# Values of 16 of 22 feature blocks with x1's parts as the fixed operand, and weight loads without a limit on blocks under way

### What does this kernel compute?

```python
D_MODEL, SEQ, D_FF, CONV_WIDTH = 1024, 512, 2816, 3
# ... stick-breaking and forgetting attention, gates, projection: mix
x = layer_norm(DEEPNORM_ALPHA * x + mix, ln1_g[l], ln1_b[l])          # called x1 here
u = jnp.einsum('bsd,df->bsf', x, w_up[l])
u_gate, u_val = jnp.split(u, 2, axis=-1)
a = jax.nn.gelu(causal_depthwise_conv(u_gate, w_conv[l], b_conv[l]), approximate=False) * u_val
ffn = jnp.einsum('bsf,fd->bsd', a, w_down[l])
x = layer_norm(DEEPNORM_ALPHA * x + ffn, ln2_g[l], ln2_b[l])
```

### What does the change do?

For feature blocks 0 to 15 the values are formed in two groups of eight blocks. A block of the stream is then 128 rows of w_up by the 1024 value columns of a group ("rows"); it is split into high and low parts like a down block, and x1's two parts are the fixed operand. The 64 rows of high-part sums and the 64 rows of low-part sums are copied from PSUM, and eight small float32 products with a stacked identity add them and turn them back to features by tokens (`fold_group`). Blocks 16 to 21 keep the old form. Seven places hold high parts (three of them where the attention's tiles were), GpSimd forms the low parts of the rows blocks and of six down blocks, the order of the stream is new, four down products are left for the end in place of six, and the wait on the block four places ahead is gone. The diff, cut to its core:

```diff
 MAIN = SEQ // N_CORES
 HALO = CONV_WIDTH - 1
 NQ = HALO + MAIN
-LAG = 4
-A_SLOTS = 7
-LAG_END = 6
+A_SLOTS = 8
+G_SLOTS = 10
+GROUP = 8
+N_ROWS = 2 * GROUP
+DOWNS = {f: [f - GROUP] for f in range(GROUP, 2 * GROUP)}
+DOWNS.update({16: [8, 9], 17: [10, 11], 18: [12, 13], 19: [14, 15], 20: [16], 21: [17]})
+END_DOWNS = ((18, 19), (20, 21))
 
 
 N_F = KB
...
 N_OUT = N_OF["out", 0]
 N_FFN = len(ORDER)
 
-FFN = []
-for _f in range(FB):
-    FFN += [("gate", _f), ("val", _f)]
-    if LAG <= _f < FB - LAG_END + LAG:
-        FFN.append(("down", _f - LAG))
-FFN += [("down", _f) for _f in range(FB - LAG_END, FB)]
+FFN = [("gate", 0)]
+for _f in range(1, FB):
+    FFN.append(("gate", _f))
+    if _f < GROUP:
+        FFN.append(("rows", _f - 1))
+    if _f == GROUP - 1:
+        FFN.append(("rows", _f))
+    if GROUP <= _f < 2 * GROUP:
+        FFN.append(("rows", _f))
+    if _f >= N_ROWS:
+        FFN.append(("val", _f))
+    FFN += [("down", _d) for _d in DOWNS.get(_f, ())]
+FFN += [("down", _f) for _pair in END_DOWNS for _f in _pair]
 N_UP = {block: N_FFN + i for i, block in enumerate(FFN)}
 N_BLOCKS = N_FFN + len(FFN)
 RING = 22
-IN_FLIGHT = 4
 X_SLOTS, H_SLOTS = 8, 2
 SLOTS = RING + X_SLOTS + H_SLOTS
...
+HI_SLOTS, LATE_HI_SLOTS = 4, 3
+
+EARLY_HIGHS = [("rows", r) for r in range(GROUP - 1)]
+HIGHS = {5: [("rows", 7)], 6: [("rows", 8)]}
+HIGHS.update({f: [("rows", f + 2), ("down", f - 7)] for f in range(7, 14)})
+HIGHS.update({14: [("down", 7)], 15: [("down", 8), ("down", 9)], 16: [("down", 10), ("down", 11)],
+              17: [("down", 12), ("down", 13)], 18: [("down", 14), ("down", 15)], 19: [("down", 16)],
+              20: [("down", 17), ("down", 18)], 21: [("down", 19), ("down", 20), ("down", 21)]})
+POOL_DOWNS = (9, 11, 13, 15, 17, 19)
+ACTIVATES = {f: [f - GROUP] for f in range(GROUP, 2 * GROUP)}
+ACTIVATES.update({16: [8, 9, 10], 17: [11, 12, 13], 18: [14, 15, 16], 19: [17], 20: [18], 21: [19, 20, 21]})
+LOWS = {7: [0], 8: [1], 9: [2], 10: [3], 11: [4], 12: [5], 13: [6], 14: [7], 15: [8], 16: [10], 17: [12], 18: [14],
+        19: [16], 20: [18]}
+END_LOWS = (20, 21)
...
 HALF = D_MODEL // len(OUT_BANKS)
 
 START_FILL, NORM_FILL, FILL_BANK = 10, 15, 0
-GATE_BANK, VAL_BANK, DOWN_BANK = 0, 2, 4
+GATE_BANK, ROWS_BANK, DOWN_BANK, FOLD_BANK = 0, 2, 4, 6
+VAL_BANKS = (2, 3, 6)
 
 
 def layer(nc, xT, x_own, x_rows, w_stream, cols, rows, ident_in, masks, out):
...
                 elif SLOT[n] >= RING:
 
                     used(sp, n_key(UNITS - 1))
-                if n >= RING:
-
-                    arrived(sp, n - IN_FLIGHT)
                 sp.dma_start(raw(n), w_stream[n, :, :]).then_inc(raw_in[SLOT[n]], 16)
 
             for k in range(KB):
...
         @block.gpsimd
         def _(pool):
 
-            for j, n in enumerate(SPLIT[:SPLIT_INDEX[N_UP["down", 0]]]):
-                pool.wait_ge(hi_ready, j + 1)
+            for n in POOL_LOWS:
+                pool.wait_ge(hi_ready, SPLIT_INDEX[n] + 1)
                 if n == N_F:
-                    w = w_hi[:, j % HI_SLOTS, :]
+                    w = high_of(n)
                     nc.gpsimd.tensor_tensor(f_columns(w, 1), f_columns(raw(n), 1), plain(f_columns(w, 0)),
                                             ALU.subtract).then_inc(lo_ready, 1)
                     continue
-                nc.gpsimd.tensor_tensor(low(n), raw(n), plain(w_hi[:, j % HI_SLOTS, :]),
+                nc.gpsimd.tensor_tensor(low(n), raw(n), plain(high_of(n)),
                                         ALU.subtract).then_inc(lo_ready, 1)
 
         @block.scalar
...
             turned_copy(UNITS - 1)
 
             table(SET_LN_EXP)
+            for block_ in EARLY_HIGHS:
+                high(N_UP[block_])
 
             act.wait_ge(r_aggred, 1)
             nc.scalar.activation(r_log[0:NQ], r_mv[0:NQ, 1:2], ACT.Ln, bias=ln_eps[0:NQ]).then_inc(r_logged, 1)
@@ -509,6 +577,18 @@
             nc.scalar.activation(r_0[0:NQ], r_log[0:NQ], ACT.Exp, scale=-0.5).then_inc(r_rooted, 1)
 
             table(SET_GELU)
+
+            for h in range(2):
+                ks = slice(4 * h, 4 * h + 4)
+                act.wait_ge(x1_ready, 4 * h + 4)
+                nc.scalar.activation(x1_parts[:, ks, 0:MAIN], x1T[:, ks, HALO:NQ], ACT.Copy).then_inc(x1_high, 1)
+
+            def rows_copy(g):
+
+                act.wait_ge(rows_half, g + 1)
+                if g > 0:
+                    act.wait_ge(folded, g)
+                nc.scalar.activation(row_values[:, 0:512], bank(ROWS_BANK), ACT.Copy).then_inc(rows_out[0], 1)
 
             for f in range(FB):
                 used(act, N_UP["gate", f])
@@ -517,14 +597,14 @@
                                      scale=col[:, COL_CW + CONV_WIDTH * f + 2:COL_CW + CONV_WIDTH * f + 3]
                                      ).then_inc(cv_biased, 1)
                 act.wait_ge(cv_done, f + 1)
-                if f >= 2:
-
-                    act.wait_ge(act_ready, f - 1)
-                nc.scalar.activation(gelu[:, f % 2, :], conv[:, f % 2, :], ACT.Gelu).then_inc(gelu_done, 1)
-                if f >= LAG - 1:
-                    high(N_UP["down", f - LAG + 1])
-            for f in range(FB - LAG + 1, FB):
-                high(N_UP["down", f])
+                if f >= G_SLOTS:
+
+                    act.wait_ge(act_ready, f - G_SLOTS + 1)
+                nc.scalar.activation(gelu[:, f % G_SLOTS, :], conv[:, f % 2, :], ACT.Gelu).then_inc(gelu_done, 1)
+                if f % GROUP == GROUP - 1 and f < N_ROWS:
+                    rows_copy(f // GROUP)
+                for block_ in HIGHS.get(f, ()):
+                    high(N_UP[block_])
             table(SET_LN_EXP)
 
 
...
                 nc.vector.scalar_tensor_tensor(x1T[:, k, :], four(X1_BANK + k // 4)[:, k % 4, :],
                                                col[:, COL_LN_G + k:COL_LN_G + k + 1], bias_kept[:, k, :],
                                                ALU.mult, ALU.add).then_inc(x1_ready, 1)
+
+            def x1_low(h):
+
+                ks = slice(4 * h, 4 * h + 4)
+                dve.wait_ge(x1_high, h + 1)
+                nc.vector.tensor_tensor(x1_parts[:, ks, MAIN:2 * MAIN], x1T[:, ks, HALO:NQ], plain(x1_parts[:, ks, 0:MAIN]),
+                                        ALU.subtract).then_inc(x1_split, 1)
+
+            def rows_copy(g):
+
+                used(dve, N_UP["rows", GROUP * (g + 1) - 1])
+                if g > 0:
+                    dve.wait_ge(folded, g)
+                nc.vector.tensor_copy(row_values[:, 512:1024], bank(ROWS_BANK + 1)).then_inc(rows_out[1], 1)
+
+            dve.wait_ge(x1_ready, KB)
+            x1_low(0)
+
             def down_low(f):
 
                 n = N_UP["down", f]
                 dve.wait_ge(hi_ready, SPLIT_INDEX[n] + 1)
-                nc.vector.tensor_tensor(low(n), raw(n), plain(w_hi[:, SPLIT_INDEX[n] % HI_SLOTS, :]),
+                nc.vector.tensor_tensor(low(n), raw(n), plain(high_of(n)),
                                         ALU.subtract).then_inc(down_lo_ready, 1)
 
             def activate(f):
 
                 j = f % 2
                 dve.wait_ge(gelu_done, f + 1)
-                used(dve, N_UP["val", f])
-                nc.vector.tensor_tensor(a_raw[:, j, :], bank(VAL_BANK + j)[:, 0:MAIN], gelu[:, j, :],
+                if f < N_ROWS:
+                    dve.wait_ge(folded, f // GROUP + 1)
+                    values = bank(FOLD_BANK + f // GROUP)[:, MAIN * (f % GROUP):MAIN * (f % GROUP + 1)]
+                else:
+                    used(dve, N_UP["val", f])
+                    values = bank(VAL_BANKS[(f - N_ROWS) % 3])[:, 0:MAIN]
+                nc.vector.tensor_tensor(a_raw[:, j, :], values, gelu[:, f % G_SLOTS, :],
                                         ALU.mult).then_inc(act_ready, 1)
                 dve.wait_ge(act_ready, f + 1)
                 if f >= A_SLOTS:
@@ -794,13 +898,16 @@
                     dve.wait_ge(before, f + 1)
                     nc.vector.scalar_tensor_tensor(conv[:, j, :], bank(GATE_BANK + j)[:, tap:tap + MAIN], col[:, c:c + 1],
                                                    conv[:, j, :], ALU.mult, ALU.add).then_inc(after, 1)
-                if f > 0:
-                    activate(f - 1)
-                if f >= LAG - 1:
-                    down_low(f - LAG + 1)
-            activate(FB - 1)
-            for f in range(FB - LAG + 1, FB):
-                down_low(f)
+                if f == 0:
+                    x1_low(1)
+                for d in ACTIVATES.get(f, ()):
+                    activate(d)
+                if f % GROUP == GROUP - 1 and f < N_ROWS:
+                    rows_copy(f // GROUP)
+                for d in LOWS.get(f, ()):
+                    down_low(d)
+            for d in END_LOWS:
+                down_low(d)
 
             m = slice(0, MAIN)
             for h in range(2):
...
                     last = block_product(bank(GATE_BANK + f % 2)[:, 0:NQ], raw(n)[:, P * k:P * (k + 1)], x1T[:, k, :], k == 0, k == KB - 1)
```

(113 more changed lines are left out.)

### What did one profiled run look like?

The page is one execution under the profiler, slowest core; times in us unless marked ns, Lnnn a source line. Parts: engine busy times, 40 slices in busy tenths (PEclk is TensorE's granted clock), DMA queues, the critical chain, the costliest instruction groups (busy, mean ns, idle before and its releaser), DMA issues.

```text
span 271.2 us, 7599 instructions; the slowest of 8 cores (263.2 to 271.2 us)
## 1 busy us (share of the span) xinstructions
PE 249.4 (92%) x3224; PEld 195.6 (72%) x3225; DVE 175.0 (65%) x368; ACT 111.6 (41%) x173; POOL 41.4 (15%) x21
## 2 busy tenths in 40 slices
PE   8999999998999999999998599888999999999560
PEld 3788888787777888788887433587988888888340
DVE  1327962588879879797687901754466666667565
ACT  3427421134662573553257400333244443444361
POOL 0557945500033006003000000000000000000000
PEclk9999999999999999999999999996888888888775
DMA  6999999999995494948668999999999998993001
GB/s 160 292 293 333 336 342 298 247 339 297 333 315 153 169 269 162 306 176 254 198 194 224 293 275 308 251 274 347 330 319 334 330 338 297 301 369 128 1 2 39
DMA packets 20169, 69.35 MB, mean 256 GB/s; under 512 B 2273, under 2 KB 2529, under 8 KB 20135
## 3 DMA queue, kind: packets, MB, share of 16 engines
q1 hardware_dynamic: 20135, 68.86, 80.8%
HBM read 68.58 MB, written 0.26 MB: 254 GB/s over the span
## 4 chain that ended last, share of the span: by engine, by line
PE 77%; DVE 12%; ACT 4%; issue 3%; DMA 2%; SPq 0%; DVEq 0%; ACTq 0%
PE ps L833 75%; PE ps L972 2%; DMA ring<-w_stream_in 2%; DVE ring_lo L770 2%; ACT w_hi L416 1%; DVE sb_t L686 1%; DVE k_parts L653 1%; DVE r_parts L741 1%; DVE bn_parts L811 1%; DVE k_sums L597 1%; DVE y L809 0%; DVE r_rows L738 0%; DVE sb_t L689 0%; DVE sb_z L664 0%; DVE f_low L589 0%
## 5 line engine op out<-in xcount | busy, mean ns | idle before, releaser
L400 POOL TENSOR_TENSOR ring_lo<-ring,w_hi 128x1024 fp32r<-128x1024 f32 x16 | 39.9, 2512 | 86.7 <-ACT w_hi L416 79.5
L416 ACT ACTIVATE w_hi<-ring 128x1024 fp32r<-128x1024 f32 x31 | 32.2, 1049 | 24.0 <-PE ps L833 17.7
L833 PEld LDWEIGHTS ps<-x1T,ring 128*64 128x64 f32 x960 | 33.6, 153 | 6.5 <-issue 6.5
L833 PE MATMUL ps<-x1T,ring 128*64 128x66 f32 (+1 forms) x960 | 35.5, 240 | 2.2 <-issue 2.2
L833 PE MATMUL ps<-x_hi,w_hi 128*128 128x512 f32 x72 | 29.0, 403 | 0.0
L833 PE MATMUL ps<-x_lo,w_hi 128*128 128x512 f32 x72 | 28.1, 391 | 0.0
L770 DVE TENSOR_TENSOR ring_lo<-ring,w_hi 128x1024 fp32r<-128x1024 f32 x16 | 19.5, 1225 | 11.6 <-ACT w_hi L416 11.6
L550 DVE TENSOR_TENSOR x_lo<-x_raw,x_hi 128x512 fp32r<-128x512 f32 x8 | 16.0, 2027 | 16.5 <-ACT x_hi L421 16.5
L833 PE MATMUL ps<-w_hi,a_parts 128*128 128x512 f32 x44 | 22.2, 505 | 3.8 <-DVE ring_lo L770 3.8
L833 PE MATMUL ps<-own,ring 128*64 128x66 f32 x768 | 25.6, 222 | 0.0
L833 PEld LDWEIGHTS ps<-own,ring 128*64 128x64 f32 x768 | 23.9, 137 | 1.7 <-issue 1.7
(11 more groups left out here) (126 smaller groups left out, 384.9 us busy)
## 6 DMA issues: line engine op xcount, KB each, us to landing
ring<-w_stream_in SPq DMA_DIRECT2D x102, 512.0 KB, 6.5
ring_x<-w_stream_in SPq DMA_DIRECT2D x16, 512.0 KB, 6.6
x_raw<-xT_in SPq DMA_DIRECT2D x8, 256.0 KB, 12.7
ring_h<-w_stream_in SPq DMA_DIRECT2D x4, 512.0 KB, 7.0
ring<-w_stream_in SPq DMA_DIRECT2D x2, 256.0 KB, 4.4
vb_row<-rows_in SPq DMA_DIRECT2D x1, 512.0 KB, 12.2
ln_rows<-rows_in SPq DMA_DIRECT2D x2, 256.0 KB, 9.6
own<-x_own_in SPq DMA_DIRECT2D x1, 264.0 KB, 16.7
```

The lines of the kernel that those rows point to most:

```text
L400: nc.gpsimd.tensor_tensor(low(n), raw(n), plain(w_hi[:, j % HI_SLOTS, :]), ALU.subtract).then_inc(lo_ready, 1)
L416: nc.scalar.activation(w_hi[:, j % HI_SLOTS, :], raw(n), ACT.Copy).then_inc(hi_ready, 1)
L833: return nc.tensor.matmul(out_, lhs, rhs, start=start, stop=stop, skip_group_check=True)
```

### How fast was the old version?

| | |
|---|---|
| time, median of 3 runs | 271.6 us (270.94 to 271.69) |
| profiled execution, its own time | 273.01 us |
| its span, slowest core (core 6) | 271.2 us |
| spans of cores 0 to 7 | 264.9, 263.2, 266.8, 265.0, 265.4, 265.0, 271.2, 267.0 us |
| mean granted TensorE clock, cores 0 to 7 | 0.983, 0.980, 0.977, 0.977, 0.973, 0.968, 0.923, 0.927 |
| core 6, 190 to 250 us: PE busy; granted clock | 100%; 0.81 |
| core 6, 190 to 250 us: VectorE busy, of every 10 us | 5.2 to 6.7 us |
| core 6: TensorE's wait ahead of the first down product | 2.15 us (182.2 to 184.4 us) |
| core 0, 200 to 240 us: PE busy; granted clock | 91 to 96%; 1.00 |
| core 0, 219 to 239 us in the chain that ended last | three pieces of "DMA ring<-w_stream_in", 5.78, 7.04 and 6.50 us |
| DMA over the span, core 6 | 69.35 MB, mean 256 GB/s; 295 to 344 GB/s from 190 to 240 us |

### Faster or slower?

The edit cost 7.6% of the run time.

The changed kernel takes 300.9 us (median of 4 runs, 291.03 to 316.92) against 271.27 us before; the ratio of the undisturbed runs is 1.076, 95% interval 1.069 to 1.083. It is slower by about 20 us, and the prediction of 267.5 us fails in direction.

What follows compares the result with a forecast made beforehand. The prediction took slowest core 6 to bound the kernel, through TensorE and then the tail of weight splits. It summed +2.3 + 1.3 - 2 - 4.2 = -2.6 us, perhaps another 1.5 saved, to 267.5 us, between 262 and 273.

Steps and rivals of the forecast that it cites:

- Every matmul counts: Feed-forward stage on slowest core 6, clock 0.81: TensorE busy without a break from 190 to 250 us, so each matmul adds time.
- A rows block costs what a value block costs: Feed-forward stage, TensorE: a rows block and a value block each take 1.16 us, so sixteen blocks gain nothing.
- the folds add 2.3 us: Feed-forward stage, TensorE: two folds, each costing like a value block, add 2.3 us together.
- The stall of 2.15 us ahead of the first down product: Before the first down product: the stall should vanish, since eight gate blocks now precede it; minus 2 us.
- Seven buffers take the wait out of the tail: Last block's convolution to reading the finished half: ScalarE's 4.16 us wait goes, 12.6 us becomes some 8.4; minus 4.2.
- Perhaps 1.5 us from weights that come earlier: Feed-forward stage: perhaps another 1.5 us saved, since the other cores, at full clock, wait for weights there.
- The strongest way to slower: Feed-forward stage: VectorE's subtracts double beside busy GpSimd, its load of 6.5 in 10 fills up, 276 us; slower had 0.17.
- the work ahead of the last convolution: Stream before the tail: folds +2.3 us, one down product moved in from the tail +1.3, vanished stall -2.

### Why was the prediction wrong?

The main cause: GpSimd's subtracts of weight blocks and VectorE's work from SBUF to SBUF exclude each other, and the change laid 22 GpSimd subtracts of 2.4 us beside VectorE's work in the late part of the kernel. VectorE's own subtract went from 1.23 to 2.56 us wherever the two met, a cast of 64 columns from 0.2 to as much as 2.39 us, and TensorE waited behind them: 12.5 us for activations from VectorE on core 7, and 0.4 us for low parts from GpSimd, between the first and the last convolution. That stretch, from the first to the last convolution, grew from 65.7 to 68.1 us (cores 0 to 5) to 86.9 to 88.5. With all the low parts given to VectorE and GpSimd idle, the whole computation took 76 to 78 us there, and the spans of cores at nearly full clock went from 284.6 to 289.2 us down to 270.0 to 274.1. With GpSimd's subtracts cut to 64 of 1024 columns (the rest of those low parts left out) the spans were 265.5 to 269.8 us and the stretch 73.7 to 74.3 us on six of the cores; with GpSimd kept busy on constants behind these short subtracts the stretch was 85 us, though no result of the long work was waited for (GpSimd was busy for 44 us of it, against 32 in the changed kernel, so the size isn't matched). So some 14 of the 20 us lost in the stretch go with the collision on these cores; about 6 stay without it.

Point by point, as the prediction put it:

- *Every matmul counts, since TensorE is busy without a break on the slowest core.* This held before the change (core 6, clock 0.81). After it TensorE idled, as said, for 12.5 us of the stretch for activations, and no core of the profiled execution was at 0.81.
- *A rows block costs what a value block costs; the folds add 2.3 us.* Right, with a slip on the way: the 64 matmuls of 2.3 us are one gate and one value block, 32 instructions each, and not two of each; 1.16 us a block is right. In the changed kernel the starts at 187.63 us (rows) and 188.76 us (the next gate) are 1.13 us apart and a gate block takes 1.09; a fold starts at 197.33 and the next product at 198.37. This was never where the time would come from.
- *The stall of 2.15 us ahead of the first down product vanishes.* Wrong. It moved: at 202.25 us TensorE had waited 2.68 us for the first activations, which VectorE makes behind a subtract that took 2.56 us beside GpSimd's.
- *Seven buffers take the wait out of the tail, minus 4.2 us.* ScalarE's 4.16 us wait for a place to write a high part went, the gain didn't come: from the last convolution to the reading of the first half are 11.6 us against 12.6. Here it was the lateness of GpSimd's result: TensorE waited 3.47 us for the low part of down block 19, made in 2.35 us, and the granted clock was 0.50 for the products behind the wait. With GpSimd's subtracts cut to 64 columns the same piece is 7.3 us (253.07 to 260.39) and the clock 1.00 for these products, so the mechanism held, 5.3 us in place of 4.2, and was given back.
- *Perhaps 1.5 us from weights that come earlier.* It didn't come. The last blocks land between 240 and 250 us in both kernels (DMA share 0.49 on core 0 before, 0.45 on core 7 after). With the limit on blocks under way put back (a load waits for the block four places ahead) a block lands 6.5 us after its issue in place of 16.4, and the stretch is 88 us as without it.
- *The strongest way to slower: VectorE's subtracts double, 276 us, with a chance of 0.17.* This is what happened, at 291 to 294 us and not 276, and it is the step that failed: the sum put GpSimd's help beside VectorE at no cost at all. I had the row that shows it (VectorE subtracts of 512 columns took 2.03 us on the mean near a busy GpSimd, and the later ones of 1024 columns 1.23) and priced it as a load: VectorE is busy 6.5 of 10 us, so there is room. But the held-up subtract stands in the middle of a closed chain, convolution, activations, down product, next gate, and what it loses is added to the feature block: 1.3 us a subtract, and from block 9 to 15 5.3 us a block in place of 4.1 with short subtracts. The small casts, of which I said nothing, wait too, up to 2.2 us. And the sum took the two engines' throughputs as adding, which they didn't: VectorE was busy for 54.4 us of the stretch with GpSimd's help, and for 54.3 with 15 instructions more and GpSimd idle.

What the change gains without the collision is small or nothing, and this too the sum had wrong: it priced the work ahead of the last convolution at 1.6 us more, and with short subtracts it is about 6 us more. With the low parts all on VectorE, the whole computation, the spans are 3 to 11 us above those of the cores at like clock before (263.2 to 266.8 us); with short subtracts they are 2 to 3 us above. With ScalarE, besides, making the down block's high part ahead of the rows block's in feature blocks 7 to 13, the time is 0.991 of that before (0.985 to 0.997), and both of the last two leave work out. The stretch stays 5 to 9 us longer than before (72.9 and 74.5 us against 65.7 to 68.1); the trace shows TensorE waiting for activations that VectorE forms behind the newest block's taps, a loop of 4.05 us a block. That this loop costs the rest is not shown: it wasn't undone in a run.

### What carries over to other kernels?

Before moving an elementwise operation to an idle GpSimd, list what VectorE does meanwhile from SBUF to SBUF: in this kernel the two engines took turns on such work, and a short VectorE operation on the critical path paid for a whole GpSimd instruction. A row whose time is several times that of the same operation elsewhere is a price to put into the sum, on the chain that it lengthens, and not a risk to be named at the end. Where both engines must be used, let the one on the critical path come first: turning two ScalarE instructions round in seven feature blocks, so that VectorE's subtract started ahead of GpSimd's, took 7 us off the stretch.

### What did the runs show of the hardware?

A VectorE operation that is held up ends a little sooner after GpSimd's end than its own time alone: the 1024-column subtract ended 1.08 us after it, in all eight meetings on core 7 of the changed kernel, though it takes 1.22 alone; a cast that takes 0.2 ended 0.04 us after, and the 64-column subtract of a_parts that takes 0.23 ended 0.08 after (from 247.40 us, 2.29 us long). That is some 0.15 us less each time; why wasn't tested. VectorE operations with an operand in PSUM (282 ns convolution taps, 216 ns products) didn't get longer, also inside a GpSimd subtract, so here the collision is one of SBUF operands and not of the engines as such.
